# Two-stage pipelining of the output projection and layernorm blocks, and a split softmax normalization, in a two-layer attention kernel

### Which function is being tuned?

```python
def _layer_norm(x, g, b):
    mu = jnp.mean(xf, axis=-1, keepdims=True)
    var = jnp.mean(jnp.square(xf - mu), axis=-1, keepdims=True)
    y = (xf - mu) * lax.rsqrt(var + LN_EPS) * g + b

def _sliding_window_attention(q, k, v, sinks):      # per block of 128 queries, 256 keys
    s = jnp.einsum('bqhgd,bkhd->bhgqk', qi, kb) * scale
    s = jnp.where(band, s, NEG_BIG)
    m = jnp.maximum(jnp.max(s, axis=-1, keepdims=True), sink)
    p = jnp.exp(s - m)
    w = p / (jnp.sum(p, axis=-1, keepdims=True) + jnp.exp(sink - m))
    return jnp.einsum('bhgqk,bkhd->bqhgd', w, vb)

def _odd_layer(...):                                # the even layer ends in the same two lines
    y = (mixed * jax.nn.silu(gate)) @ w_out
    return _layer_norm(DEEPNORM_ALPHA * x + y, ln_g, ln_b)
```

### What was edited?

`out_block` becomes `out_blocks`, which splits each block into two stages, `s0` (load, matmuls, residual, statistics) and `s1` (scale, gain, bias, store), and emits them through `run_pipeline` with two stages: at each step `s0` of block j, then `s1` of block j - 1. The small statistics tile has three copies in place of one. In the sliding-window stage `softmax_norm` is split: its add on VectorE is emitted at the end of `s1` of a pair's second unit, and the rest (`part2`) in `s2`, one step later. The other callers of `softmax_norm` use it unsplit. The half of the buffer is chosen by a counter of its own.

```diff
--- before.py
+++ after.py
@@ -201,6 +201,7 @@
         self.TW = min(512, S)
         self.NT = S // self.TW
         self.nc = bass.Bass("TRN2", target_bir_lowering=False)
+        self.snc = 0
         self.sch = Sched(self.nc)
         self.sa = SbufAlloc(self.nc)
         self.dram = {}
@@ -286,19 +287,24 @@
         self.b4[0] += 1
         return b
 
-    def softmax_norm(self, acc, W, add_row=None):
+    def softmax_norm(self, acc, W, add_row=None, split=False):
         rd, bcs, ones_f = self.rd, self.bcs, self.ones_f
-        k = self.b4[0] % 2
+        k = self.snc % 2
+        self.snc += 1
         cols = slice(k * 512, k * 512 + W)
         if add_row is not None:
             self.tt("dve", rd.ap[64:65, cols], acc.ap[64:65, 0:W], add_row[0], ALU.add, [acc, add_row[1]], [rd])
         else:
             self.ts("dve", rd.ap[64:65, cols], acc.ap[64:65, 0:W], 1e-18, None, ALU.add, None, [acc], [rd])
-        bc = self.nextbank4()
-        self.mm(bc.ap[0:64, 0:W], ones_f.ap[64:65, 0:64], rd.ap[64:65, cols], True, True, [ones_f, rd], [bc])
-        self.act(bcs.ap[0:64, cols], bc.ap[0:64, 0:W], AF.Ln, [bc], [bcs])
-        self.act(bcs.ap[0:64, cols], bcs.ap[0:64, cols], AF.Exp, [bcs], [bcs], scale=-1.0)
-        return cols
+        def part2():
+            bc = self.nextbank4()
+            self.mm(bc.ap[0:64, 0:W], ones_f.ap[64:65, 0:64], rd.ap[64:65, cols], True, True, [ones_f, rd], [bc])
+            self.act(bcs.ap[0:64, cols], bc.ap[0:64, 0:W], AF.Ln, [bc], [bcs])
+            self.act(bcs.ap[0:64, cols], bcs.ap[0:64, cols], AF.Exp, [bcs], [bcs], scale=-1.0)
+            return cols
+        if split:
+            return part2
+        return part2()
 
     def mem_units(self, mkT, mv, mqT, mixT, PT, ea, tq, zc, accc, groups):
         B = self
@@ -350,18 +356,40 @@
                      [memb, wb], [ps])
             B.copy("act", mv.ap[:, mb, :, 0:64], ps.ap[:, 0:256].rearrange("p (h d) -> p h d", h=4), [ps], [mv])
 
-    def out_block(self, j, mixT, wo, x_src, xr_t, vv_t, st, gbc, bbc, y_dst, nextbank):
+    def out_blocks(self, nblk, mixT, wo, x_src, xr, vv, sts, gbc, bbc, y_dst, nextbank):
         B = self
-        B.dma(xr_t.ap, x_src.ap[j * 128:(j + 1) * 128, :], [x_src], [xr_t])
-        for n in range(2):
-            ps = nextbank()
-            for kc in range(KC):
-                B.mm(ps.ap[:, 0:512], mixT.ap[:, kc, j * 128:(j + 1) * 128], wo.ap[:, kc, n * 512:(n + 1) * 512],
-                     kc == 0, kc == KC - 1, [mixT, wo], [ps])
-            B.op("dve", lambda e, ps=ps, n=n: e.scalar_tensor_tensor(
-                vv_t.ap[:, n * 512:(n + 1) * 512], xr_t.ap[:, n * 512:(n + 1) * 512], ALPHA, ps.ap[:, 0:512],
-                ALU.mult, ALU.add), [ps, xr_t], [vv_t])
-        return layer_norm_store(B, vv_t, xr_t, st, gbc, bbc, y_dst, j)
+        outs = []
+        units = []
+        nb = len(xr)
+        for j in range(nblk):
+            xr_t, vv_t, st = xr[j % nb], vv[j % nb], sts[j % nb]
+
+            def s0(j=j, xr_t=xr_t, vv_t=vv_t, st=st):
+                B.dma(xr_t.ap, x_src.ap[j * 128:(j + 1) * 128, :], [x_src], [xr_t])
+                for n in range(2):
+                    ps = nextbank()
+                    for kc in range(KC):
+                        B.mm(ps.ap[:, 0:512], mixT.ap[:, kc, j * 128:(j + 1) * 128], wo.ap[:, kc, n * 512:(n + 1) * 512],
+                             kc == 0, kc == KC - 1, [mixT, wo], [ps])
+                    B.op("dve", lambda e, ps=ps, n=n: e.scalar_tensor_tensor(
+                        vv_t.ap[:, n * 512:(n + 1) * 512], xr_t.ap[:, n * 512:(n + 1) * 512], ALPHA, ps.ap[:, 0:512],
+                        ALU.mult, ALU.add), [ps, xr_t], [vv_t])
+                B.op("dve", lambda e: e.tensor_reduce(st.ap[:, 0:1], vv_t.ap, AX.X, ALU.add), [vv_t], [st])
+                B.ts("dve", st.ap[:, 1:2], st.ap[:, 0:1], -1.0 / D, None, ALU.mult, None, [st], [st])
+                B.op("act", lambda e: e.activation(out=xr_t.ap, in_=vv_t.ap, func=AF.Square, bias=st.ap[:, 1:2], scale=1.0,
+                                                   accum_out=st.ap[:, 2:3]), [vv_t, st], [xr_t, st])
+                B.act(st.ap[:, 3:4], st.ap[:, 2:3], AF.Ln, [st, B.eps_col], [st], scale=1.0 / D, bias=B.eps_col.ap[:, 0:1])
+                B.act(st.ap[:, 3:4], st.ap[:, 3:4], AF.Exp, [st], [st], scale=-0.5)
+
+            def s1(j=j, vv_t=vv_t, st=st):
+                B.ts("dve", vv_t.ap, vv_t.ap, st.ap[:, 1:2], st.ap[:, 3:4], ALU.add, ALU.mult, [vv_t, st], [vv_t])
+                B.tt("dve", vv_t.ap, vv_t.ap, gbc.ap, ALU.mult, [vv_t, gbc], [vv_t])
+                B.tt("pool", vv_t.ap, vv_t.ap, bbc.ap, ALU.add, [vv_t, bbc], [vv_t])
+                outs.append(B.dma(y_dst.ap[j * 128:(j + 1) * 128, :], vv_t.ap, [vv_t], [y_dst]))
+
+            units.append([s0, s1])
+        run_pipeline(units, 2)
+        return outs
 
     def rope_evac(self, psK, psP, out_ap, w, cosT, sinS, tmpa, tmpb, out_t, scale=None):
         self.tt("dve", tmpa.ap[:, 0:w], psK.ap[:, 0:w], cosT.ap[:, 0:w], ALU.mult, [psK, cosT], [tmpa])
@@ -819,16 +847,14 @@
     bbc = B.tile([128, D], F32, "bbc")
     xr = [B.tile([128, D], F32, "xr%d" % i) for i in range(3)]
     vv = [B.tile([128, D], F32, "vv%d" % i) for i in range(3)]
-    st = B.tile([128, 8], F32, "st")
+    sts = [B.tile([128, 8], F32, "st%d" % i) for i in range(3)]
     fz2 = B.tile([128, 16], F32, "fz2")
-    phaseC_tiles = [wo, gbc, bbc, st, fz2] + wst2 + xr + vv
+    phaseC_tiles = [wo, gbc, bbc, fz2] + sts + wst2 + xr + vv
     B.op("pool", lambda e: e.memset(fz2.ap, 0.0), [], phaseB_tiles + phaseC_tiles)
     B.load_w(w_o, D, wo, wst2)
     B.dma(gbc.ap, ln_g.ap[0:1, :].partition_broadcast(128), [ln_g], [gbc])
     B.dma(bbc.ap, ln_b.ap[0:1, :].partition_broadcast(128), [ln_b], [bbc])
-    outs = []
-    for j in range(NEB):
-        outs.append(B.out_block(j, mixT, wo, x_own, xr[j % 3], vv[j % 3], st, gbc, bbc, y_out, nextbank))
+    outs = B.out_blocks(NEB, mixT, wo, x_own, xr, vv, sts, gbc, bbc, y_out, nextbank)
     B.l0_tiles = phaseB_tiles + phaseC_tiles + [qT_sb, qT_df, mqT, mixT, mkT, mv]
     B.eps_ready = True
     return outs
@@ -1004,8 +1030,8 @@
     bbc = B.tile([128, D], F32, "bbc1")
     xr = [B.tile([128, D], F32, "xr1_%d" % i) for i in range(3)]
     vv = [B.tile([128, D], F32, "vv1_%d" % i) for i in range(3)]
-    st = B.tile([128, 8], F32, "st1")
-    att_tiles = [esink, esraw] + PT1 + [rd, bcs] + eas + tq + [wo1] + wst2 + [gbc, bbc] + xr + vv + [st]
+    sts = [B.tile([128, 8], F32, "st1_%d" % i) for i in range(3)]
+    att_tiles = [esink, esraw] + PT1 + [rd, bcs] + eas + tq + [wo1] + wst2 + [gbc, bbc] + xr + vv + sts
     B.op("pool", lambda e: e.memset(fz.ap, 0.0), [], proj_tiles + att_tiles + [fz])
     B.rd, B.bcs, B.b4 = rd, bcs, [0]
     B.dma(esraw.ap, sinks_x.ap[0:1, :].partition_broadcast(128), [sinks_x], [esraw])
@@ -1044,11 +1070,15 @@
                         B.tt("dve", PTt.ap[:, g * 128:(g + 1) * 128], PTt.ap[:, g * 128:(g + 1) * 128],
                              masks1.ap[:, mi, :], ALU.mult, [PTt, masks1], [PTt])
 
-                def s1(acc=acc, PTt=PTt, kvh=kvh, j=j, jsl=jsl, bi=bi, e_k=e_k):
+                hold = {}
+
+                def s1(acc=acc, PTt=PTt, kvh=kvh, j=j, jsl=jsl, bi=bi, e_k=e_k, hold=hold):
                     B.mm(acc.ap[0:65, 0:512], V1.ap[:, e_k, kvh, 0:65], PTt.ap[:, 0:512], bi == 0, bi == 1, [V1, PTt], [acc], skip=True)
-
-                def s2(acc=acc, kvh=kvh, jsl=jsl):
-                        bcol = B.softmax_norm(acc, 512, add_row=(esink.ap[64:65, kvh * 512:(kvh + 1) * 512], esink))
+                    if bi == 1:
+                        hold["p2"] = B.softmax_norm(acc, 512, add_row=(esink.ap[64:65, kvh * 512:(kvh + 1) * 512], esink), split=True)
+
+                def s2(acc=acc, kvh=kvh, jsl=jsl, hold=hold):
+                        bcol = hold["p2"]()
                         ea = eas[accc[0] % 2]
                         B.tt("dve", ea.ap[0:64, :], acc.ap[0:64, 0:512], bcs.ap[0:64, bcol], ALU.mult, [acc, bcs], [ea])
                         tqt = tq[accc[0] % 2]
@@ -1064,10 +1094,7 @@
                 units.append([s0, s1, s2 if bi == 1 else None])
     run_pipeline(units, 3)
 
-    outs = []
-    for j in range(NJ):
-        outs.append(B.out_block(j, mixT1, wo1, x1_ext, xr[j % 3], vv[j % 3], st, gbc, bbc, y_out, nextbank))
-    return outs
+    return B.out_blocks(NJ, mixT1, wo1, x1_ext, xr, vv, sts, gbc, bbc, y_out, nextbank)
 
 
 def layer_norm_store(B, vv_t, scratch, st, gbc, bbc, y_out, j):
```

### What did one profiled run look like?

How to read it: one execution, slowest core, us unless ns; L and a number is a source line. 1 busy time by engine, 2 the same in 40 slices (tenths; PEclk the granted TensorE clock), 3 DMA queues, 4 the chain that set the end, 5 groups by cost and what they waited for, 6 DMA issues and landing times.

```text
span 6913.6 us, 82065 instructions; the slowest of 8 cores (6890.3 to 6913.6 us)
## 1 busy us (share of the span) xinstructions
PE 4499.2 (65%) x17712; PEld 1540.8 (22%) x17712; DVE 3103.6 (45%) x6227; ACT 3867.2 (56%) x8068; POOL 222.2 (3%) x245
## 2 busy tenths in 40 slices
PE   4566566777887788778777667776784336743342
PEld 2233222122322232223122212221221123311110
DVE  1223231744694469446822754285344324233333
ACT  1111123799999999999777567766772111233321
POOL 1000000000000000000000000000000110000001
PEclk8787786899999999999888677867876667755556
DMA  4443531000000000000000000000001232200002
GB/s 97 85 92 78 112 84 68 1 1 1 1 26 1 1 1 26 1 1 1 25 1 1 25 1 1 1 1 1 1 1 46 73 93 55 40 2 0 1 25 70
DMA packets 103233, 197.13 MB, mean 29 GB/s; under 512 B 5361, under 2 KB 48626, under 8 KB 100466
## 3 DMA queue, kind: packets, MB, share of 16 engines
q1 hardware_dynamic: 89714, 168.42, 8.9%
q0 software_dynamic: 13056, 23.46, 2.2%
HBM read 171.09 MB, written 44.24 MB: 31 GB/s over the span
## 4 chain that ended last, share of the span: by engine, by line
PE 46%; ACT 17%; DVE 12%; issue 11%; DMA 10%; POOL 2%; ACTq 0%; DVEq 0%; SPq 0%; POOLq 0%
PE ps L237 31%; ACT arena L240 14%; PE ps L235 10%; PE ps L764 6%; DVE arena L244 5%; DMA arena<-xT_all 4%; DVE arena L676 3%; DMA arena<-x_ext 2%; ACT arena L253 2%; POOL arena L244 2%; DMA arena<-w_q 1%; DVE arena L248 1%; DMA arena<-w_mkv 1%; DVE arena L254 1%; DVE arena L361 1%
## 5 line engine op out<-in xcount | busy, mean ns | idle before, releaser
L237 PE MATMUL ps<-arena 128*128 128x512 bf16 (+10 forms) x10784 | 2869.7, 400 | 1800.8 <-ACT arena L240 372.8
L240 ACT ACTIVATE arena<-ps 128x512 bf16<-128x512 f32 (+7 forms) x5679 | 2684.1, 544 | 944.0 <-PE ps L237 758.4
L676 DVE SCALAR_TENSOR_TENSOR arena<-arena 128x512 bf16<-128x512 f32 (+3 forms) x2976 | 1689.1, 616 | 687.3 <-ACT arena L240 675.1
L237 PEld LDWEIGHTS ps<-arena 128*128 128x128 bf16 (+2 forms) x10784 | 982.4, 105 | 3637.8 <-issue 3146.6
L235 PE MATMUL ps<-arena 128*128 128x512 bf16 (+4 forms) x4128 | 1309.6, 392 | 450.8 <-DVE arena L244 247.5
L244 DVE TENSOR_TENSOR arena<-arena 128x512 bf16<-128x512 bf16 (+9 forms) x2106 | 813.1, 389 | 1062.9 <-PE ps L237 467.1
L240 ACT ACTIVATE arena<-arena 128x512 bf16<-128x512 f32 (+7 forms) x1636 | 926.2, 566 | 234.9 <-DVE arena L274 59.0
L235 PEld LDWEIGHTS ps<-arena 128*128 128x128 bf16 (+1 forms) x4128 | 382.7, 102 | 1165.5 <-issue 1007.1
L764 PE MATMUL ps<-arena 32*128 32x512 bf16 (+3 forms) x2640 | 546.5, 389 | 75.2 <-ACT arena L240 38.8
L244 DVE TENSOR_TENSOR arena<-ps,arena 128x512 f32<-128x512 f32 (+2 forms) x402 | 269.7, 686 | 666.6 <-ACT arena L240 520.8
L253 ACT CAST arena<-arena 128x512 f32<-128x512 int32 (+1 forms) x180 | 109.1, 617 | 627.8 <-DMA arena<-xT_all 298.0
(11 more groups left out here) (30 smaller groups left out, 372.3 us busy)
## 6 DMA issues: line engine op xcount, KB each, us to landing
arena<-xT_all SPq DMA_DIRECT2D x32, 1024.0 KB, 7.7
arena<-x_ext SPq DMA_DIRECT2D x56, 512.0 KB, 4.1
arena<-xT_ext SPq DMA_DIRECT2D x20, 1024.0 KB, 6.2
v_scr<-arena SPq DMA_DIRECT2D x16, 780.0 KB, 13.8
arena<-v_scr SPq DMA_DIRECT2D x6, 2080.0 KB, 11.5
kT_scr<-arena SPq DMA_DIRECT2D x16, 768.0 KB, 3.9
arena<-kT_scr SPq DMA_DIRECT2D x6, 2048.0 KB, 9.3
x_ext<-arena SPq DMA_DIRECT2D x20, 512.0 KB, 2.9
```

The costliest lines, as they stand in the source:

```text
L237: return self.op("pe", lambda e: e.matmul(out_ap, lhsT=lhsT, rhs=rhs, start=start, stop=stop), reads, writes)
L240: return self.op("act", lambda e: e.activation(out=out_ap, in_=in_ap, func=func, bias=bias, scale=scale), reads, writes)
L676: B.op("dve", lambda e: e.scalar_tensor_tensor(Pt.ap[:, cs], qc[:, cs], stab.ap[:, midx:midx + 1], Pt.ap[:, cs], ALU.is_gt if strict else ...
```

### What were the times without the change?

| | |
|---|---|
| time, median of 2 runs | 6901.53 us (6899.83 to 6903.23) |
| profiled execution, own time | 6915.16 us |
| its span, slowest core | 6913.6 us (cores 6890.3 to 6913.6) |
| PE / DVE / ACT / POOL busy | 65% / 45% / 56% / 3% |
| granted TensorE clock, mean of the cores | 0.793 to 0.797 |
| squares of the 20 layernorm blocks, even layer | 5299.0 to 5578.5 us |
| last square of the odd layer's 16 blocks | 6902.7 us |
| PE, DVE, ACT busy in 6400 to 6600 us (sliding window) | 75.45, 76.82, 64.08 us of 200 |

### Did it help?

The edit saved 1.9% of the run time.

| | before | after |
|---|---|---|
| time, median | 6909.45 us (10 runs, 6899.83 to 6962.29) | 6793.67 us (11 runs, 6751.88 to 6823.76) |
| ratio after / before | | 0.9809, 95% interval 0.978 to 0.9839 |
| span of the slowest core in the profiled execution | 6913.6 us | 6800.2 us |
| its cores | 6890.3 to 6913.6 us | 6743.4 to 6800.2 us |
| PE / DVE / ACT / POOL busy | 65 / 45 / 56 / 3% | 66 / 46 / 57 / 3% |

The kernel became 1.9% faster, 1 - 0.9809, or 132 us of 6909; the interval reaches to both sides of 2%. With either kernel some runs show one die at a lower TensorE clock than the other and take longer. The ratio is that of the means (6784.2 over 6915.9 us), which is why it says 132 us where the medians lie 116 apart: the times of after fall into two groups, and their median lies in the upper one.

What follows compares the result with a forecast made beforehand. Both changed stages were taken as bound by chains through in-order queues, no engine being full; 6901.5 - 100 (blocks) - 56 (split) = 6745 us, range 6705 to 6790.

Steps and rivals of the forecast that it cites:

- The load behind the store: Projection/layernorm blocks: load of block j+2 queues behind store of block j, so the period falls only from 14.7 to 12.3 us.
- 100 us for the blocks: Projection/layernorm stages: shorter turns and pipeline filling save 55 us with 20 blocks and 45 us with 16, 100 us together.
- 56 us for the split: Sliding window: the denominator's add goes behind four masks, not eight, starting the broadcast 1.17 us earlier, times 48 pairs, 56 us.
- 0.72 for a gain over 2%: Whole kernel: chance 0.72 of faster by over 2% (below 6763.5 us); within 2% had 0.26, slower 0.02.
- The way to slower: Load's 4.1 us doubles (+148 us) and the early add blocks VectorE before the second masks: about 6950 us; slower by over 2%: 0.02.

### Why was the prediction right in its mechanism, and 49 us too low?

The main cause of the 132 us: two waits in chains through in-order queues went away. In the projection and layernorm blocks VectorE no longer waits for ScalarE's statistics (2.46 us idle in a block before, none after; 2.4 us a turn on average), and in the sliding window the denominator's add no longer waits for the second set of four masks (1.13 us a pair). With the blocks part alone the kernel took 0.9889 of the time before (77 us), with the split alone 0.9909 (63 us).

**The load behind the store still closes the loop.** The forecast was that the two-stage pipeline would not hide the load, though it looks made for it, because the load of block j+2 is emitted after the store of block j, and so a turn would fall only from 14.7 to 12.3 us. Right: 12.4 us on average, with about 7.2 us of VectorE idle for the load in each. With the load emitted one step earlier a block took 6.2 us in the even layer and 6.5 in the odd one, and the kernel 0.9559 of the time before.

**100 us for the blocks.** The term was added up from turns that are 2.4 us shorter, a load hidden at the start of each stage, and a last store 2.3 us behind the one before it. It was too high by 10. From the first square of a stage to the issue of its last store (core 5) the even layer took 279.5 + 7.0 = 286.5 us before and 227.1 + 9.2 = 236.3 after, 50 less where the sum had 55. The odd layer took 221.0 + 6.8 = 227.8 us before and 179.0 + 9.0 = 188.0 after, 40 less where the sum had 45. The turns themselves came out as forecast, 12.4 us for 12.3. The two ends were mis-sized: the last store follows the one before it by 4.7 and 4.4 us and not by 2.3, 4.5 us in all, for a reason that stands at the end; and the first store comes 8.1 us after the first square where it came 6.8 and 6.9 us after it before, 2.5 us in all, as VectorE takes the next block's residual first. The rest lies in the 0.1 us of each turn and in one longer turn in each stage (14.3 and 13.3 us).

**56 us for the split.** Right within 2 us: the 48 adds span 52.8 us less (514.5 to 461.6), and the first comes another 1.1 us earlier after its masks, 54 in all. The add blocked nothing: the masks follow it at once.

**The sum and the chance.** 90 + 54 = 144 us is what the fastest runs and the undisturbed die show: 148 us between the fastest runs (6899.83 to 6751.88), 147 between die 0 before and die 0 after in the profiled executions. The median stands at 6793.67, 49 us above the 6745 of the forecast and 4 above the top of its range; the ratio on the time that the forecast started from, 0.9809 x 6901.53 = 6770, lies inside. 12 of the 49 are the two terms (156 - 144), 8 the median of before itself (6901.53 when the forecast was made, 6909.45 over ten runs). That makes 6765, the top of the runs of after with no die below the other. The other 29 go with what the forecast left out, a lower TensorE clock on one die; this is read from the two groups of runs, as no run sets the clock. The metric is the slowest of eight cores. In 7 of the 12 executions of after (the eleven timed ones and one more of 6781 us) one die had a mean clock of 0.788 to 0.797, where the other had 0.797 to 0.803, and they took 6781 to 6824 us; the other five took 6752 to 6765. In the profiled execution core 6 lost 38 us to core 0 between the last square of the even layer and the first add of the sliding window (607.9 us against 569.9), at a granted 0.69 against 0.76. The kernel before meets the same: of 17 runs beside the experiments 12 had a core at 0.79 or less and took 6909 us or more, and the others 6871 to 6887. So 0.72 for a gain over 2% was too sure, with a sum only 18 us past that line (6763.5 - 6745).

**What stays open**: whether the change makes the lower clock more frequent. Beside the runs of after, 8 of 10 of before lie within 6900 to 6914 us, while after spreads over 72 us; beside the experiments before spreads over 98 us by itself. A die fell below the rest with every kernel that was run, and in a stage ahead of all edits too, so its existence is not the change's doing; its rate wasn't settled. One die, or both, lay lower in 12 of the 17 runs of before, in 7 of the 12 of the whole change, in 6 of the 7 with the blocks part alone and in 6 of the 12 with the split alone.

**The way to slower** (loads twice as long, the add blocking VectorE) did not come: VectorE used a load 4.1 us after its issue on average in both stages, as before, and the masks followed the add without a gap.

### What carries over to other kernels?

A software pipeline hides a load only if the load's place in its issuing queue is ahead of whatever waits for the current turn; follow the loop through every in-order queue, the one that issues transfers too, before counting on overlap. Splitting a stage so that a small operation at the head of a long chain (here one add before a matmul, Ln and Exp) goes in front of bulk work on the same engine is cheap, and its gain could be counted here within 2 us (56 forecast, 54 measured). And where the slowest of eight cores is the metric and the clock of some of them varies from run to run, a gain near the line of decision needs a wider range than the sum of waits suggests.

### What did the hardware show?

The scale on VectorE takes 0.81 us. On core 5 of after it took 2.95 us once in each of the two stages. In either layer this is the last block, the only one whose scale comes while POOL adds the bias of the block before. Its timeline at the end of the odd layer:

```profile
6756.73 2.95 DVE L250 TENSOR_SCALAR arena<-arena 128x1024 f32<-128x1024 f32 x1
6756.80 2.34 POOL L245 TENSOR_TENSOR arena<-arena 128x1024 f32<-128x1024 f32 x1 [10.19 <-DVE arena L245]
6759.27 4.75 SPq L232 DMA_DIRECT2D y<-arena  x2
6759.79 1.23 DVE L245 TENSOR_TENSOR arena<-arena 128x1024 f32<-128x1024 f32 x1
```

2.34 + 0.81 is 3.15, near the 2.95: the scale seems to have run after POOL for the most part rather than beside it. The last two stores stand in one row, issued 4.4 us apart (4.75 less the 0.34 of the second), and the scale's 2.95 - 0.81 = 2.1 us is what they are apart beyond the 2.3 expected. The Trainium skill, "SBUF — State Buffer", section "Who interferes with whom", has VectorE's two-port modes and GpSimd hold a shared port pair in turns, for a whole instruction; the trace agrees with its 2.95 us in place of 0.81. By the same section of the Trainium skill the pair goes to whoever issues first; the recorded start of the scale is 0.07 us before that of POOL, and yet it is the scale that was drawn out, so the recorded starts don't tell who held the pair.

The other thing was how much the clock varies from run to run of one kernel: with the kernel before, a core had 0.775 to 0.80 in the mean, and the time went with it from 6871 to 6970 us. Within a die it went by pairs in the two executions looked at closely: in after cores 6 and 7 had 0.69 in a stretch where cores 4 and 5 had 0.76, and with the split alone cores 4 and 5 had 0.83 where 6 and 7 had 0.98.
